# Loading the first weight piece in two transfers, with the small vectors issued behind it

## The edit

SyncE's order was x, pieces 0, 1 and 2, the small vectors, piece 3. It is now x, piece 0 in two transfers of 512 KB (its first four and its last four row blocks), the small vectors, pieces 1, 2, 3. ScalarE's first rounding waits for the first transfer alone. Four 64-element vectors that were loaded twice, by two transfers each, come by one with a repeated source. On TensorE the turning of token tile c + 4 stands ahead of the products of tile c and no longer behind them.

```diff
+        s_first = sem("first_half_landed")
...
-        ROW_DMAS = 1 + sum(2 if k == 1 else 1 for _, k in VECTORS)
+        ROW_DMAS = 1 + len(VECTORS)
...
-            for g in range(SLOTS):
-                load(pieces[g])
+            src = columns(ins["w_in"][0], KC, W_IN["u"], T)
+            sp.dma_start(dst(0, KC, T)[:, 0:4, :], src[:, 0:4, :]).then_inc(s_first, 16)
+            sp.dma_start(dst(0, KC, T)[:, 4:8, :], src[:, 4:8, :]).then_inc(s_landed[0], 16)
             for name, k in VECTORS[1:]:
                 r0 = ROW[name]
                 v = ins[name]
                 if k == 1:
-                    for half in range(2):
-                        sp.dma_start(rows[r0:r0 + 1, 64 * half:64 * half + 64], v[0:1, :]).then_inc(s_rows, 16)
+                    sp.dma_start(rows[r0:r0 + 1, :].rearrange("a (h n) -> a h n", h=2),
+                                 v[0:1, :].unsqueeze(1).to_broadcast([1, 2, 64])).then_inc(s_rows, 16)
...
-            for name in pieces[SLOTS:]:
+            for name in pieces[1:]:
...
-                act.wait_ge(s_landed[g % SLOTS], landed)
+                if (g, h) == (0, 0):
+                    act.wait_ge(s_first, 16)
+                else:
+                    act.wait_ge(s_landed[g % SLOTS], landed)
...
                 pe.wait_ge(s_nlo, c + 1)
+                if c < 4:
+                    token_transposes(x_scaled, 0, (c + 4,))
                 w = [x[:, c, :] for x in weights(("w_in", "u", 0))]
                 for i in range(2):
                     last = three(ring_bank("u", i)[:, 0:T], [x[:, P * i:P * i + P] for x in w],
                                  (act_hi[:, c, :], act_lo[:, c, :]), c == 0, c == KC - 1)
                     if c == KC - 1:
                         last.then_inc(tile_done, 1)
-                if c < 4:
-                    token_transposes(x_scaled, 0, (c + 4,))
```

## What the kernel has to compute

```python
def first_block(x, mem, norm_mix_g, w_in, ...):
    h = rms_norm(x, norm_mix_g[l])
    p = h @ w_in[l]        # columns: q, k, v, conv (ca, cb), ssm (u)
    q = rms_norm(p[..., :s1]..., sb_q_norm_g[l])
    ...
    x = x + mixed @ w_out[l]
    ...                    # cross attention on mem, then a feed-forward
```

## The kernel as it stood

| | |
|---|---|
| median of three runs | 1137.16 us |
| the profiled execution's own time | 1132.8 us |
| its span | 1130.9 us |
| TensorE busy | 1098.0 us, 97% |
| VectorE busy | 837.4 us, 74% |
| ScalarE busy | 619.0 us, 55% |
| DMA | 169.69 MB, mean 150 GB/s |
| chain that ended last | PE 86%, DVE 5%, ACT 5%, SPq 1%, issue 1%, DMA 1% |

### Its profile

One profiled execution on the slowest core, in us unless ns is written; L12 is line 12 of the kernel. 1 busy time (PEld: TensorE's weight loads), 2 busy tenths in 40 slices (PEclk: granted clock), 3 DMA queues, 4 the chain that ended last, 5 costly groups with the idle time before them and its releaser, 6 DMA issues.

```text
span 1130.9 us, 20116 instructions
## 1 busy us (share of the span) xinstructions
PE 1098.0 (97%) x7645; PEld 971.9 (86%) x7645; DVE 837.4 (74%) x1275; ACT 619.0 (55%) x1112; POOL 40.1 (4%) x42
## 2 busy tenths in 40 slices
PE   5999999999999999999999999999999899999997
PEld 5997779999899999999876889999988688888886
DVE  5698873665788878875467588788787867878875
ACT  6753446565545545573465555455465855545544
POOL 2000000010100000010000100000010001000000
PEclk9999999999999999999999999999999999999999
DMA  9551223343657657465320366656677055657651
GB/s 298 165 187 39 76 76 100 124 152 104 202 160 214 184 153 219 136 219 154 127 65 1 113 181 191 197 171 189 195 143 175 9 150 168 177 160 220 185 160 65
DMA packets 218591, 169.69 MB, mean 150 GB/s; under 512 B 20859, under 2 KB 208290, under 8 KB 218402
## 3 DMA queue, kind: packets, MB, share of 16 engines
q1 hardware_dynamic: 217106, 164.43, 49.6%
q0 software_dynamic: 912, 4.00, 1.1%
q10 hardware_dynamic: 512, 0.40, 0.1%
HBM read 167.76 MB, written 1.05 MB: 149 GB/s over the span
## 4 chain that ended last, share of the span: by engine, by line
PE 86%; DVE 5%; ACT 5%; SPq 1%; issue 1%; DMA 1%; POOLq 0%; POOL 0%; DVEq 0%; ACTq 0%
PE bank L2542 20%; PE bank L2161 18%; PE bank L2090 11%; PE bank L2092 10%; PE bank L2091 10%; PE bank L2544 10%; PE bank L2155 2%; PE bank L2156 2%; PE bank L2157 2%; DVE wlo L1427 1%; DVE arena L1420 1%; ACT arena L1370 1%; DVE wlo L1837 1%; SPq L702 1%; DMA arena<-in_ssm_lam_im_dram 1%
## 5 line engine op out<-in xcount | busy, mean ns | idle before, releaser
L2542 PE MATMUL bank<-mem_pair,whi 128*128 128x512 f32 x1056 | 375.8, 399 | 0.7 <-DVE xT L1758 0.7
L2544 PE MATMUL bank<-mem_pair,wlo 128*128 128x256 f32 x1056 | 296.7, 281 | 0.0
L2542 PEld LDWEIGHTS bank<-mem_pair,whi 128*128 128x128 f32 x1056 | 198.6, 188 | 47.5 <-issue 0.9
L2090 PE MATMUL bank<-act_hi,whi 128*128 128x256 f32 (+1 forms) x744 | 215.8, 290 | 2.3 <-DVE act_lo L1459 1.5
L1837 DVE TENSOR_TENSOR wlo<-raw,whi 128x1024 fp32r<-128x1024 f32 x177 | 208.9, 1221 | 5.3 <-ACT whi L1207 1.6
L2091 PE MATMUL bank<-act_lo,whi 128*128 128x256 f32 (+1 forms) x744 | 212.2, 285 | 0.0
L2092 PE MATMUL bank<-act_hi,wlo 128*128 128x256 f32 (+1 forms) x744 | 212.0, 285 | 0.0
L1427 DVE TENSOR_TENSOR wlo<-raw,whi 128x1024 fp32r<-128x1024 f32 (+3 forms) x137 | 162.0, 1224 | 65.6 <-ACT whi L783 64.5
L2544 PEld LDWEIGHTS bank<-mem_pair,wlo 128*128 128x128 f32 x1056 | 199.7, 189 | 0.8
L1207 ACT ACTIVATE whi<-raw 128x1024 fp32r<-128x1024 f32 x180 | 179.7, 1045 | 0.3 <-PE bank L2161 0.3
L1227 ACT ACTIVATE arena<-arena 128x256 f32<-128x256 f32 x66 | 27.6, 418 | 249.4 <-DVE arena L1420 249.4
(11 more groups left out here) (237 smaller groups left out, 1418.9 us busy)
## 6 DMA issues: line engine op xcount, KB each, us to landing
raw<-in_ffn_w_in_dram SPq DMA_DIRECT2D x132, 512.0 KB, 5.2
raw<-in_ffn_w_out_dram SPq DMA_DIRECT2D x33, 1024.0 KB, 5.0
raw<-in_w_in_ab_dram SPq DMA_DIRECT2D x11, 1024.0 KB, 6.2
raw<-in_w_in_dram SPq DMA_DIRECT2D x9, 1024.0 KB, 7.6
raw<-in_xa_wk_dram SPq DMA_DIRECT2D x4, 1024.0 KB, 5.4
raw<-in_xa_wv_dram SPq DMA_DIRECT2D x4, 1024.0 KB, 5.2
raw<-in_w_out_dram SPq DMA_DIRECT2D x4, 1024.0 KB, 5.0
raw<-in_xa_wq_dram SPq DMA_DIRECT2D x4, 1024.0 KB, 5.0
```

The costliest lines, as they stand in the source:

```text
L2090: pe.matmul(dst, w[0], a[0], start=start, stop=False, **kw)
L2542: pe.matmul(b[:].rearrange("p (h t) -> p h t", h=2), w[0][:, k, g, :], mem_pair[:, :, k, :], start=k == 0, stop=False, skip_group_check=True)
L2544: last = pe.matmul(b[:, 0:T], w[1][:, k, g, :], mem_hi[:, k, :], start=False, stop=k == KC - 1, skip_group_check=True)
```

## A guess before measuring

TensorE was taken as the bound. Wait 3.75, start 0.9 and half clock about 2.6 made 7 us, but ScalarE's chain left 1.9, up to 2.6 more if the clock holds: 1134.5 us, range 1129.5 to 1138.5.

## Timing with the edit

Slower: a run takes 0.56% more time than it did.

The median of the kernel after is 1141.21 us beside 1134.18 for the kernel before in the same comparison, a ratio of 1.0056 with a 95% interval of 1.004 to 1.0071: 0.56% slower. Each of the two kernels has one far slower execution (1535.84 us before, 1346.69 us after), which its median counts and the ratio leaves out. The profiled execution took 1139.76 us, with a span of 1137.8 us, 6.9 us above the span of before.

The account below looks back on a forecast made before the run.

Parts of the forecast that it names:

- TensorE's wait for the small vectors: Before the first cb tile, TensorE idles 3.75 us until the last small vector lands; the change removes this.
- ScalarE's chain of work: From 20.5 us to `tap` at 31.1, 10.6 us without pause; moves forward 0.9 plus about 1 us, leaving 1.9.
- the sum: First 36 us, if nothing else held TensorE: 3.75 wait, 0.9 start, about 2.6 half clock, together 7 us.
- strongest way to the other side: Vectors delay pieces 1 and 2; ScalarE's chain and second cb tile about 3 us later: about 1140; slower 0.05.
- the row with ScalarE's unbroken work from 20.5 us on: Profile before: ScalarE busy without a pause from 20.5 us until `tap` is evacuated at 31.1 us.
- the pause to move from ahead of the first `cb` tile to ahead of the second: First cb tile runs early, then TensorE idles some 4 us before the second; the clock probably falls there.
- The low clock's price: Stretch after the vector wait: clock 0.50, 14 products in 3 us instead of 28; about 2.6 us.

## Afterwards

### Why the prediction was wrong

**What the change cost, and by what.** The forecast was a small gain, 1134.5 us from 1137.16. The time rose instead, by 0.56% (medians 1134.18 and 1141.21 us in one comparison, interval of the ratio 0.4 to 0.71%). The cause is the place of the small vectors in SyncE's order: their 21 issues last from 2.8 to 11.7 us, so weight pieces 1 and 2 are issued at 11.8 and 12.2 us and no longer at 2.1 and 2.9, and piece 2 lands at 28.0 us instead of 19.0. With that order alone put into the kernel before, it took 1142.95 us (ratio 1.0064); with that order alone undone in the changed kernel, 1132.89 us (ratio 0.9984). The other parts, the two transfers of piece 0, the joined vectors and the turning ahead of products, cost nothing.

**The step that failed.** The prediction counted TensorE's wait for the small vectors (3.75 us) as a gain, and rightly: that wait is gone. It also saw that ScalarE's chain of work, from the rounding of piece 1 to the evacuation of the turned vectors (`tap`), holds the second `cb` tile. But it let that chain move forward by as much as ScalarE's work on piece 0 ends earlier, by 1.9 us, and so took for granted that pieces 1 and 2 would be there; their delay stood at nothing in the sum. In the profile after, ScalarE was ready at 19.6 us, 0.9 earlier than before, and then waited 4.16 us for piece 1 and 2.25 us for piece 2. Together that is 5.5 us later, and `tap` did come 5.4 us later (36.55 us, before 31.11).

The prediction had this delay as its strongest way to the other side, priced at 3 us, and gave slower only 5 in 100. That the price led to about 1140, near the measured 1141.21, is luck: it was added to 1137.16, the median of three runs, and the rise was twice as large, 6.9 us between the two profiled spans. What the prediction held in hand was the row with ScalarE's unbroken work from 20.5 us on: a chain with no pause has no slack for a late input. It should have set the issue times of the kernel before against that, 25 issues, most of them of about 0.3 us.

**Why none of the delay was made up.** Piece 2 was issued 9.3 us later and landed 9.0 us later, though of SyncE's large transfers only piece 1 was still ahead of it by then. From 9 to 15 us the DMA engines moved 102 and 224 GB/s where they had moved 360 and 352: 1.2 MB less, or 3.3 us at 350 GB/s. Then mem and six smaller loads, 2 MB, which GpSimd starts when piece 0 has landed, competed with the pieces. With the six held until piece 2 was there, piece 2 landed at 22.3 us, though issued at 11.7, and the kernel took 1137.14 us (ratio 1.0019). In that profile the second `cb` tile started at 30.87 us, where the kernel before has 31.99 and the changed kernel 36.60. With pieces 1 and 2 issued early by ScalarE, the same loads did no harm either: it started at 31.25 us. So the lateness needed both, the late issue and GpSimd's loads beside it, and the two have no separate prices that add up.

The Trainium skill, in "DMA: Bandwidth & Descriptors", section "Issuing engines are not separate DMA queues", says that transfers started by SyncE, ScalarE and GpSimd run on the same 16 DMA engines and interleave there; the trace agrees, with 15.8 us for piece 2 beside all of GpSimd's loads and 10.5 without the six. That section calls the time to start a transfer usually small beside the transfer itself; for one piece that holds here (0.40 us to issue piece 1, 12 us until it landed), but 21 small starts in a row took 9 us, as long as 3 MB take at 350 GB/s.

**The clock.** The prediction expected the pause to move from ahead of the first `cb` tile to ahead of the second, and the clock to fall there instead. It fell at both. TensorE idled 4.28 us (for piece 1) and then 4.02 us (for `tap`), and the granted clock was 0.50 behind each, so that the second tile took 5.3 us where it had taken 3.2. With the second pause filled by unused products the tile started as late as in the changed kernel, but at a clock of 1.00 it took 3.0 us, and the profiled span fell from 1137.8 to 1135.5 us. The loss at the end of that tile, 6.7 us, is thus 4.6 us of lateness and 2.1 us of low clock.

**What was right.** The low clock's price, 2.6 us in the sum, was about that size (5.3 against 3.0 us for one tile). And ScalarE's chain does take the gain away: where `tap` was in time and the vectors early, the pause only moved to ahead of the second `cb` tile, 3.20 us with pieces 1 and 2 issued by ScalarE (1133.6 us, ratio 1.0002) and 3.90 us with GpSimd's loads held, each with the tile behind it at half clock. With the order alone undone, ScalarE was ready 1.84 us earlier, close to the 1.9 of the forecast, but then waited 1.94 us for piece 3, and `tap` came at 31.12 us, no earlier than before. So no kernel without the delay was faster than the one before by more than the noise.

### What to carry to other kernels

Moving a batch of small transfers ahead of large ones costs their issue time on the issuing engine (9 us for 21 here), and then whatever other queues have started in the meantime; ask which engine has no pause between the large transfer and the next wait of the bottleneck, since it passes the delay on whole. A wait that ends last hides the next one, so before removing it read what the consumer needs after it: here `tap`, for which it waits another 4 us. Add to each new pause of TensorE the price of the low clock behind it, if the granted clock falls: here 2.1 us behind a pause of 4.0.

### What the runs showed of the hardware

A short pause of TensorE that every kernel here has between 94 and 104 us, of 1.1 to 2.2 us, is sometimes followed by a fall of the clock and sometimes not, and its length doesn't decide it: in six of eight profiles the granted clock stays at 1.00, the one with the longest pause (2.2 us, in the kernel with its earlier pause filled in steps) among them; it fell behind 1.2 and 1.4 us, in the profiles of the kernel before with the new order alone and of the changed kernel with the order undone. With the order alone put into the kernel before, the windows read (PE, PEld, DVE, ACT, POOL busy, PEclk, DMA share, GB/s)

```profile
100.00:105.00 5.00, 3.79 (x42) 2.19 (x32) 2.40 (x3) 1.44 (x3) 0.00 (x0) 0.98 0.00 0
105.00:110.00 5.00, 5.00 (x12) 2.77 (x12) 3.46 (x5) 1.82 (x5) 0.00 (x0) 0.50 0.02 3
110.00:115.00 5.00, 5.00 (x23) 4.68 (x22) 3.89 (x6) 2.45 (x5) 0.00 (x0) 0.50 0.00 0
```

and in the changed kernel

```profile
100.00:105.00 5.00, 3.48 (x94) 1.98 (x75) 3.88 (x4) 0.21 (x1) 0.00 (x0) 1.00 0.24 83
105.00:110.00 5.00, 5.00 (x23) 3.30 (x22) 2.61 (x4) 3.24 (x7) 0.00 (x0) 1.00 0.02 3
```

That fall costs about 4.5 us: from the turning of mem to the end of the span it is 1100.2 to 1100.4 us in the two profiles with it and 1095.5 to 1096.2 in the six without. The repeated times of one kernel lie in two groups nearly that far apart: with GpSimd's loads held, four of ten executions took 1133.1 to 1134.2 us, at a mean granted clock of 0.994 to 0.996, and six 1137.1 to 1137.7, at 0.991 to 0.993. That the six are executions with this fall is likely but not shown, since only the one of 1133.51 us was profiled, which has no fall; which executions fall stays open. So a median can move by more than the start of that turning does: 1141.21 us, the changed kernel's, lies between its two groups, 1138.3 to 1139.8 and 1142.7 to 1144.0. In the lower groups alone the medians are 1133.75 us before and 1139.23 after, so the loss doesn't hang on these groups.
